# A fused mixer and expert kernel: eight filler products at the head of each state-space group, and the rounding and low halves of the weights one place sooner

**Profiler page.** The page is one execution under the profiler, slowest core; times in us unless marked ns, Lnnn a source line. Parts: engine busy times, 40 slices in busy tenths (PEclk is TensorE's granted clock), DMA queues, the critical chain, the costliest instruction groups (busy, mean ns, idle before and its releaser), DMA issues. The chain is left out here.

```text
span 4335.9 us, 50841 instructions
## 1 busy us (share of the span) xinstructions
PE 3832.7 (88%) x19207; PEld 3074.5 (71%) x19207; DVE 2475.6 (57%) x4067; ACT 1524.7 (35%) x2294; POOL 870.4 (20%) x445
## 2 busy tenths in 40 slices
PE   6989989979998588888789979979799999999995
PEld 3778976548887577777655438867688788888884
DVE  2647860137778377777600139999755454545454
ACT  3423421035555254555510033346522232323231
POOL 0220002003333011111111014412144221212120
PEclk8989999989999799999899989989899999999997
DMA  4110003311110111111042223325655343434231
GB/s 178 44 40 28 32 17 115 127 73 45 49 49 25 51 35 44 44 44 40 20 160 92 112 98 110 119 102 192 223 202 194 113 140 102 140 102 139 103 137 42
DMA packets 135462, 403.35 MB, mean 93 GB/s; under 512 B 16368, under 2 KB 55136, under 8 KB 125664
## 3 DMA queue, kind: packets, MB, share of 16 engines
q1 hardware_dynamic: 135264, 400.68, 26.9%
HBM read 348.18 MB, written 52.45 MB: 92 GB/s over the span
## 5 line engine op out<-in xcount | busy, mean ns | idle before, releaser
L2654 POOL TENSOR_TENSOR ex_vl<-ex_v,ex_vh 128x1024 fp32r<-128x1024 f32 x80 | 191.8, 2398 | 685.7 <-ACT ex_vh L2642 685.7
L2638 ACT ACTIVATE ex_ab<-ps 128x512 f32<-128x512 f32 x80 | 47.8, 598 | 611.2 <-PE ps L346 611.2
L344 PE MATMUL ps<-ex_xh,ex_ul 128*128 128x512 f32 x640 | 250.0, 391 | 9.7 <-DVE ex_ul L2661 9.7
L344 PE MATMUL ps<-hT_high,ma_wl 128*128 128x384 f32 (+1 forms) x576 | 232.5, 404 | 25.1 <-DVE ma_wl L3608 25.1
L2680 DVE TENSOR_TENSOR ex_acc<-ex_acc,ps 128x512 f32<-128x512 f32 x160 | 109.7, 688 | 248.0 <-PE ps L346 248.0
L1822 DVE TENSOR_TENSOR mg_sg<-mg_sg,ps 128x512 f32<-128x512 f32 x32 | 22.0, 688 | 399.8 <-PE ps L1771 365.1
L345 PE MATMUL ps<-ex_xl,ex_uh 128*128 128x512 f32 x640 | 249.7, 390 | 0.0
L346 PE MATMUL ps<-ex_xh,ex_uh 128*128 128x512 f32 x640 | 249.7, 390 | 0.0
L344 PE MATMUL ps<-ex_vh,ex_al 128*128 128x512 f32 x640 | 249.0, 389 | 0.0
L345 PE MATMUL ps<-ex_vl,ex_ah 128*128 128x512 f32 x640 | 249.0, 389 | 0.0
L346 PE MATMUL ps<-ex_vh,ex_ah 128*128 128x512 f32 x640 | 249.0, 389 | 0.0
(11 more groups left out here) (539 smaller groups left out, 10355.4 us busy)
## 6 DMA issues: line engine op xcount, KB each, us to landing
ex_u<-in_peer_u SPq DMA_DIRECT2D x80, 512.0 KB, 4.2
ex_v<-in_peer_v SPq DMA_DIRECT2D x80, 512.0 KB, 4.1
gates_by_expert<-sg_gbuf SPq DMA_DIRECT2D x8, 4096.0 KB, 15.1
ma_w<-in_w_in_ma SPq DMA_DIRECT2D x48, 512.0 KB, 3.6
ev_v<-in_peer_v SPq DMA_DIRECT2D x48, 512.0 KB, 3.6
hg_w<-in_w_in_hg SPq DMA_DIRECT2D x40, 512.0 KB, 3.5
ex_g<-gates_by_expert SPq DMA_DIRECT2D x20, 1024.0 KB, 4.8
mg_wg<-in_w_merge SPq DMA_DIRECT2D x16, 1024.0 KB, 5.0
```

Source lines behind the costliest of these rows:

```text
L344: pe.matmul(out, a[1], b[0], start=start, stop=False)
L2638: act.activation(ab[:, j % 2, :], ps[:, j % 2, :], ACT.Gelu).then_inc(h_read, 1)
L2654: pool.tensor_tensor(vl[:, j], v[:, j % 2], vh[:, j].bitcast(F32), ALU.subtract).then_inc(vl_ready, 1)
```

**Old kernel.**

| | before |
|---|---|
| time, median of 3 | 4338.0 us |
| the profiled execution's own time, and its span | 4337.69 us, 4335.9 us |
| granted TensorE clock, mean | 0.946 |
| busy: TensorE, VectorE, ScalarE, GpSimd | 3832.7 (88%), 2475.6 (57%), 1524.7 (35%), 870.4 us (20%) |
| weight products of the groups, from first to last | 1459.5 to 2112.4 us |
| weight products of the heads, from first to last | 951.2 to about 1375 us |
| from 1603 to 2124 us (521 us): TensorE busy, VectorE busy | 440.71, 379.00 us |
| granted clock from 1674 to 1683, 1686 to 1691, 1703 to 1745 us | 1.00, 0.50, 1.00 |
| a filler unit of 384 columns, from its start to the next one's (1707.18 to 1707.70 us) | 0.52 us |
| a step between two groups to the next one (turning of B at 1601.96, 1773.58 us, two groups apart) | 85.8 us each |

**Reference program.**

```python
# every projection of the mixer: u is (768 tokens x 1024), all in float32
proj = jnp.einsum('btd,de->bte', u, lw['w_in'])

# recurrence heads, per head: forget gates, chunk scan forwards and backwards, gated output
f = lb + (1 - lb) * jax.nn.sigmoid(f_raw)          # logf = log(f), k = 1 - f
o_f, s_hf = hgrn2_chunk_scan(q, k_f, iv, lf_f, s_init[0])
o_b, s_hb = hgrn2_chunk_scan(_flip(q), _flip(k_b), _flip(iv), _flip(lf_b), s_init[1])
o = rms_norm(o_f + _flip(o_b), lw['hg_norm_w']) * jax.nn.silu(og)

# state-space groups, per group: five-tap convolution and silu of x, B and C, then the chunk scan
xb = jax.nn.silu(centred_dwconv(xb, ...)); cm = jax.nn.silu(centred_dwconv(cm, ...))
cb = jnp.einsum('btgn,bsgn->bgts', cc, bc)
lmat = jnp.exp(jnp.where(causal, lcum[..., :, None] - lcum[..., None, :], -jnp.inf))
y_intra = jnp.einsum('bgts,bgjts,bsgjp->btgjp', cb, lmat, xg)
y_inter = jnp.einsum('btgn,bgjpn,bgjt->btgjp', cc, hg, jnp.exp(lcum))
hs = jnp.exp(llast) * hs + jnp.einsum('bsgn,bgjs,bsgjp->bgjpn', bc, dec_out, xg)
yz = rms_norm((y + d * x) * jax.nn.silu(z)) * lw['ma_norm_w']
```

**Patch.** In the state-space groups TensorE places eight units of filler ahead of the turning of B at the head of each group, and each of the eight slots has one unit less, so a group still has 72. ScalarE's copy of a group's last lot and the rounding of the tile after it (`evict(m + 8)`, `high(n + 6 + X1)`) move from the end of a group to the next group, behind the sigmoids of B and C. The rounding of B's and C's tiles comes one slot sooner (0 and 2, from 1 and 3), and VectorE's low halves of B, C, Z0 and Z1 one slot sooner (1, 3, 5, 6, from 2, 4, 6, 7). In the recurrence heads the rounding of the second next tile FF stands ahead of `near(h + 1, 1)` in step 13 and not behind it in step 14, and its low half moves from step 14 to step 13, ahead of `mixed(h + 1, 1)`.

```diff
 # recurrence heads, ScalarE
                         if at == 13 and not last:
+                            high(n + 5 + FF)
                             near(h + 1, 1)
-                        if at == 14 and not last:
-                            high(n + 5 + FF)
 # recurrence heads, VectorE
                         if at == 13 and not last:
                             weighted(h + 1, 0)
-                        if at == 14:
                             low(n + 5 + FF)
-                            if not last:
-                                mixed(h + 1, 1)
+                        if at == 14 and not last:
+                            mixed(h + 1, 1)
 # state-space groups
-        SLOT = (9, 9, 9, 8, 7, 6, 4, 4)
+        SLOT = (8, 8, 8, 7, 6, 5, 3, 3)
 # TensorE
                 for g in range(G):
+                    fill(8)
                     for half in range(2):
                         turned(g, 2, half)
 # ScalarE
                     opened(g, C)
                     act.preload_act_table_set("natural_log_exp_and_others")
+                    if g > 0:
+                        evict(9 * g + 8)
+                        high(n + X1)
                     copied(g, B)
...
                             if s == 0:
                                 evict(m)
+                                high(n + B)
                             if s == 1:
                                 evict(m + 1)
-                                high(n + B)
                             if s == 2:
                                 evict(m + 2)
+                                high(n + C)
                             if s == 3:
                                 evict(m + 3)
-                                high(n + C)
...
                         copied(g + 1, X1)
-                        evict(m + 8)
-                        high(n + 6 + X1)
                         act.preload_act_table_set("sigmoid_and_others")
 # VectorE
-                        if s in (2, 4, 6, 7):
-                            low(n + (B, C, Z0, Z1)[(2, 4, 6, 7).index(s)])
+                        if s in (1, 3, 5, 6):
+                            low(n + (B, C, Z0, Z1)[(1, 3, 5, 6).index(s)])
```

**After the run.** The edit hardly moved the run time (-0.28%).

The changed kernel takes 4326.97 us (median of 9 runs, 4324.32 to 4334.3) against 4339.65 us for the kernel before on the same chips (median of 9). The ratio is 0.9972, with a 95% interval of 0.9964 to 0.9981. It is 12.7 us faster; 4288 us had been forecast, with a range of 4275 to 4308 us.

A forecast was written before the change was run, and what follows sets the result against it. TensorE was taken to set the pace of both stages, except at their seams. Six groups (38 us), the last group (4) and the heads (12) sum to 54 us; less a little for returning waits, 4288 us, range 4275 to 4308.

The forecast's parts named there:

- The forecast's sum: Whole kernel: 38 us from six groups, 4 from the last group and 12 from the heads, 54 us together.
- 38 us summed for six groups: State-space groups with filler: 6.4 us saved in each of six, from the seam and the slots together.
- The gated B comes 3.6 us sooner: Seam between groups: ScalarE's wait (2.11 us), copy (0.59) and rounding (1.05) leave the path to the sigmoid of B.
- Eight units fill what is left of the gap: Group head: eight filler units of 0.52 us, 4.2 us of work, leave TensorE hardly any wait at the seam.
- Slots 0 to 3 give 1.0 us net: Slots 0 to 3: four units fewer give back 2.1 us, less a wait of about 1.1 us in slot 0.
- a new wait of 1.1 us for the first lot's copy: Slot 0: TensorE's filler waits about 1.1 us for a copy standing behind the norm's two activations.
- That TensorE has no wait in these slots: Slots 0 to 3: TensorE never waits, so four units fewer give back 4 x 0.52 = 2.1 us.
- Slots 4 to 7 get 1.8 us shorter: Slots 4 to 7: C's low half, 2.3 us, leaves the chain behind slot 3, for about 1.8 us.
- That TensorE is held by the chain in these slots: Slots 4 to 7: VectorE and ScalarE set the pace through the masked decays; fewer filler units alone give nothing.
- The heads give 12 us: Recurrence heads: rounding first uses ScalarE's idle 1.50 us, bringing the tile 1.7 us sooner; seven heads, 12 us.

**Why the prediction was wrong.**

**The main cause of the measured outcome.** The kernel got 12.7 us faster and not some 50, because the reordering in the heads gave nothing, and because in the groups the earlier roundings and low halves cost 14 us: they gather TensorE's idle time into one wait of 5.45 us, and the dense stretch behind it runs at a mean clock of 0.76. The parts of the change have opposite signs, and two of them depend on each other. ScalarE's last copy and rounding moved behind the sigmoids of B and C, alone, bring the kernel before from 4339 to 4315.8 us. The reordering in the heads alone gives 4339.2 us, nothing. With the groups' roundings and low halves left where they were, and all the rest of the change, the kernel takes 4313.2 us; the whole change takes 4327.0. So the gain is the copy's order (23 us), the filler's move adds at most 3 us to it (4313.2 against 4315.8 us, a difference that the runs don't resolve), and the earlier halves in the groups give 14 us back. Which of these it is, the earlier roundings on ScalarE or the earlier low halves on VectorE, no run separates. In the groups, the earlier halves let TensorE run through slots 4 to 7 faster than the masked decays come. It then stands idle once, 5.45 us, ahead of slot 7, and the clock is at half for much of the stretch behind: 19.53 us at a mean clock of 0.76, where the kernel with late halves takes 15.23 us at 1.00 for as many products. With late halves TensorE waits for them at two places inside slots 4 to 7 instead (about 2.6 and 3.1 us), and the half clock falls inside these slots, where VectorE and ScalarE set the pace: they take 27.4 to 28.9 us instead of 26.5. A whole group takes 83.6 us with late halves and 85.4 with early ones.

The forecast's sum was 54 us, and 12.7 came. The heads are 12 us of the difference. The groups are 30: of 38 us summed for six groups, 7.8 came (from 515.6 to 507.7 us). In most of the groups 6.0 us are missing against the sum: 4.1 behind slot 7, at the low clock (19.53 us against 15.4), 1.4 in slots 4 to 7, and 0.4 ahead of them.

Point by point:

- *The gated B comes 3.6 us sooner once the copy and the rounding stand behind its sigmoid.* Right. With this part alone the wait at the seam fell from 5.70 to 2.1 us, and the stretch from slot 7 to the next group from 16.9 to 13.3 us.
- *Eight units fill what is left of the gap.* Right as a matter of waits: no wait for B is left in the six groups with filler. But 4.2 us of units are more than the 2.1 us of gap that the copy's new place leaves: TensorE comes to the turning of B 2.1 us after B is ready, and gets most of that back behind it, where it waits for VectorE in any case (3.5 us with four units at the head, 2.0 with eight). In all the filler's move is worth at most 3 us.
- *Slots 0 to 3 give 1.0 us net, with a new wait of 1.1 us for the first lot's copy.* Nearly right. The wait is there, 1.0 us in each of six groups. From the turning of B to the product of slot 3 the group got 2.7 us shorter. Of these, 1.8 us lie ahead of the first product that waits for VectorE's copy of a state (9.92 us behind the turning of B before, 8.11 now): the filler delayed only the turning, not VectorE's chain. The half clock behind the old wait at the seam seems to have cost nothing there: with four units at the head, and a clock of 0.96 in this piece, these 9.92 us are 10.0. Behind that product it is 0.9 us (32.13 to 31.27). That TensorE has no wait in these slots was misread: it waited there 1.3 to 1.9 us for this copy before, and waits 2.0 now.
- *Slots 4 to 7 get 1.8 us shorter, as a low half of 2.3 us leaves the chain.* Wrong in size: they went from 26.84 to 26.48 us. Between the masked decays of slots 4 and 5 VectorE did get faster, from 8.56 to 7.32 us (start to start, 1732.75 and 1741.31 us before, 1808.17 and 1815.49 now). From slot 5 to slot 6 it is 6.22 us in both. From slot 6 to slot 7 it got slower, from 8.39 to 9.27 us: C's low half had left these slots, but all four moved, so Z1's came in ahead of the masked decays of slot 7, in the place of Z0's, and waits 0.35 us there for its rounding. Two low halves stand in this chain before and after; the forecast took one out and put none in. And the half that left gave less than its 2.3 us. In the kernel before, this low half (two SBUF inputs) runs beside a GpSimd product that begins 0.06 us ahead of it, and takes 2.31 us where others take 1.22. With the low half gone, the operation that now stands there takes 1.39 us instead of 0.40: the delay stayed, and only the work left. The Trainium skill, page "SBUF — State Buffer", section "Who interferes with whom", says that a VectorE instruction with two SBUF inputs contends with a GpSimd instruction that reads SBUF. The low half's row agrees: 2.31 us beside the GpSimd product, 1.22 without.
- *That TensorE is held by the chain in these slots was seen, but not what follows from it.* This is the step that failed in the groups. The forecast counted a unit taken from a slot with slack as nothing. It leaves idle time instead, and with the earlier halves that idle time gathers into one wait of 5.45 us, directly ahead of the stretch where TensorE has no slack. The clock did not stand in the sum at all, neither as a gain at the seam nor as a cost behind slot 7, and it was put at nothing without a reason. Two neighbouring groups of the changed kernel show its price: with the same waits, one takes 82.7 us with a clock of 0.90 behind slot 7, the next 85.5 us with 0.76.
- *What half a clock costs.* Of the 19.53 us at a mean clock of 0.76, 4.7 us are lost to the clock (19.53 x 0.24); the stretch was 4.3 us longer than at full clock. The Trainium skill, page "TensorE: Matmul & The Clock Gate", section "HAM oscillation — how this bites in real kernels", puts the penalty at the throttled time times one half. In this stretch, where TensorE has no slack, the rows agree: 4.7 us by that rule, 4.3 us measured. In slots 4 to 7 of the kernel with late halves they do not: at a mean clock of 0.88 it gives 3.3 us of 27.45, and the stretch is 1.0 us longer than the changed kernel's 26.48 at 0.98.
- *The heads give 12 us.* Wrong: 0. The rounding did move into ScalarE's idle time, but the low half took 2.06 us instead of 1.47, beside a GpSimd subtraction that itself took 2.02 us instead of 1.03. The wait fell by 1.0 us, from 3.04 to 2.04, and not by 1.7; and behind five of the six shorter waits the clock went to half (products of 0.52 us instead of 0.34), where it had done so behind one of the six longer ones. With the reordering in the heads alone, a step from one of these waits to the next went from 54.5 us to 53.6 where the clock stayed, and to 55.1 where it fell. So the gain of 1.0 us a head is there, and a fall of the clock costs 1.5.

Two explanations formed after the result fell as well. That the units taken from slots 4 to 7 are the whole loss: with four units at the head and none from these slots, the wait ahead of slot 7 was shorter (2.5 to 4.1 us), but the time was 4328.9 us, as another wait, behind the turning of B, had grown from 2.0 to 3.5 us, with half clock behind it. They are part of it: with the four units taken from slots 4 to 7 instead the kernel took 4339.6 us. That the filler's move costs the time: with it alone undone the kernel took 4369.2 us. The earlier rounding needs the filler to be ahead; without it, ScalarE waits 4.69 us in slot 0 for TensorE to finish with the buffer. The two parts must be judged together.

What stays open: which waits the clock follows. It fell behind waits of 2.04 us in the heads and not behind most of 3.04 us, nor behind one of 2.0 us at the head of the changed kernel's groups; with late halves it fell behind that same wait in every second group. Groups of one run with the same program differed by 2.8 us through it.

**What to carry to other kernels.**

Before moving filler or preparation sooner, mark each stretch as paced by the engine that takes the filler or by others. In a stretch paced by others, taking filler out or feeding it better shortened next to nothing here, and moved that engine's idle time to the end of the stretch. Where that end bordered on dense TensorE work, the half clock behind the wait was paid almost in full; two waits inside the slack cost less than one at its end. When several preparations move by one place, list what enters each stretch and not only what leaves it. And try each part of a change of order alone, as one part may hold more than the whole gain.

**What the runs showed of the hardware that was not expected.**

- A shorter wait can cost as much as a longer one: in the heads, waits of 3.04 us with the clock mostly staying at 1.00, and waits of 2.04 us with the clock falling to 1.2 GHz behind five of six, gave the same time for the kernel (4339.1 and 4339.2 us).
- Over seven kernels that differ only in order, a group of the state-space stage takes 68.2 to 70.4 us, and on top of that its waits (9.6 to 14.3 us) and the clock's share (2.5 to 7.1 us). Few waits alone did not make a fast kernel: two kernels have waits of 9.6 us, and their groups take 85.3 us with a clock's share of 6.8 and 83.0 us with one of 4.8.
- Moving an instruction away from a collision with GpSimd may hand the delay to the next one: 1.1 us of excess on the low half before, 1.0 us of excess on the convolution's first step after, though that step reads only one tensor, besides columns of factors.
